# Low parts of seven weight slabs made by VectorE instead of GpSimd in a hybrid decoder layer

## The diff under test

The constant from which GpSimd makes no low parts moves from WO + 3 to MO, and the half slab of GpSimd at the border falls away. VectorE gets seven more calls of `shared_rest`, for MO to MO + 3 and WO to WO + 2, each a subtraction of 128 x 1024 values placed between the other work of its program. For WO + 3 its subtraction grows from 128 x 512 to 128 x 1024. TensorE now waits for these slabs on VectorE's semaphore.

```diff
-SHARED_FROM, POOL_PIECE = WO + 3, 2
+SHARED_FROM, POOL_PIECE = MO, 2
...
 def pool_tiles(step):
 
-    return KD if step < SHARED_FROM else 4 if step == SHARED_FROM else 0
+    return KD if step < SHARED_FROM else 0
...
                 take(MQ + 2)
+                shared_rest(PLACE[MO])
                 dve.wait_ge(states_in, 16)
                 sum_weights(0)
                 window_copy(2)
                 window_norm(3)
                 weigh_scores(2)
                 take(MQ + 3)
+                shared_rest(PLACE[MO + 1])
                 sum_weights(1)
                 weigh_scores(3)
                 window_copy(3)
+                shared_rest(PLACE[MO + 2])
                 sum_weights(2)
                 sum_weights(3)
                 floor_of(0)
                 split_mix(0)
                 split_mix(1)
+                shared_rest(PLACE[MO + 3])
                 divisor(0)
                 split_mix(2)
                 split_mix(3)
                 scale_head(0)
+                shared_rest(PLACE[WO])
                 floor_of(1)
                 divisor(1)
                 mix_head(0)
                 scale_head(1)
                 mix_head(1)
+                shared_rest(PLACE[WO + 1])
                 floor_of(2)
                 divisor(2)
                 split_mix(H)
...
                 split_mix(H + 2)
                 split_mix(H + 3)
+                shared_rest(PLACE[WO + 2])
```

## The program it belongs to

```python
proj = x @ w_in
h = mlstm_chunkwise(q, k, v, i_pre, f_pre, ...)            # 4 heads of 128
h = h * rsqrt(mean(h * h, -1) + NORM_EPS)
h_ml = h * ml_g * sigmoid(mo)                              # mo: the output gates
x = layer_norm(ALPHA * x + concat([h_ml, h_swa]) @ w_out)
gate, up = split(x @ w_ffn_in)
x = layer_norm(ALPHA * x + (silu(gate) * up) @ w_ffn_out)
```

## The kernel as it stood

| | before |
|---|---|
| median of 3 runs | 523.67 us (520.77 to 523.91) |
| the profiled execution's own time | 523.49 us |
| its span on the slowest core | 521.7 us (cores: 517.7 to 521.7) |
| granted TensorE clock, share of full speed | 0.992 to 0.995 |
| TensorE busy | 507.1 us (97%) |
| VectorE busy | 300.8 us (58%) |
| ScalarE busy | 204.8 us (39%) |
| GpSimd busy | 90.4 us (17%) |
| share of TensorE in the chain that ended last | 87% |
| share of VectorE in it | 5% |

### Its profile

One profiled execution on the slowest core, in us unless ns is written; L12 is line 12 of the kernel. 1 busy time (PEld: TensorE's weight loads), 2 busy tenths in 40 slices (PEclk: granted clock), 3 DMA queues, 4 the chain that ended last, 5 costly groups with the idle time before them and its releaser, 6 DMA issues.

```text
span 521.7 us, 9153 instructions; the slowest of 8 cores (517.7 to 521.7 us)
## 1 busy us (share of the span) xinstructions
PE 507.1 (97%) x3750; PEld 478.4 (92%) x3750; DVE 300.8 (58%) x581; ACT 204.8 (39%) x338; POOL 90.4 (17%) x126
## 2 busy tenths in 40 slices
PE   9999999999999999999999999999999999999991
PEld 7799898988998999988989999999899999999991
DVE  3613212213212482385879787898798898656645
ACT  4621222021102312074455665445465464544423
POOL 0200000000000744243854102012111110000004
PEclk9999999999999999999999999999999999999997
DMA  8942205303310044147232454357645555666622
GB/s 223 297 123 82 82 2 153 107 24 84 122 41 0 1 123 122 41 143 195 90 102 83 161 163 161 122 167 214 190 160 196 169 194 167 181 169 183 185 91 82
DMA packets 26097, 67.79 MB, mean 130 GB/s; under 512 B 4146, under 2 KB 8488, under 8 KB 25928
## 3 DMA queue, kind: packets, MB, share of 16 engines
q1 hardware_dynamic: 26056, 67.21, 42.4%
HBM read 63.88 MB, written 3.44 MB: 129 GB/s over the span
## 4 chain that ended last, share of the span: by engine, by line
PE 87%; DVE 5%; DMA 4%; ACT 2%; issue 1%; SPq 0%; DVEq 0%; ACTq 0%
PE psum L693 17%; PE psum L694 16%; PE psum L695 16%; PE psum L674 5%; PE psum L676 5%; PE psum L675 5%; PE psum L658 5%; PE psum L659 5%; PE psum L660 5%; PE psum L734 2%; DMA raw<-in_wF 2%; DMA wkraw<-in_wK 2%; DVE dsq L1465 1%; PE psum L808 1%; PE psum L819 1%
## 5 line engine op out<-in xcount | busy, mean ns | idle before, releaser
L1032 ACT ACTIVATE whi<-raw 128x1024 fp32r<-128x1024 f32 (+1 forms) x90 | 93.5, 1041 | 103.4 <-DMA raw<-in_wF 48.8
L1574 DVE TENSOR_TENSOR wlo<-raw,whi 128x1024 fp32r<-128x1024 f32 (+2 forms) x74 | 87.7, 1186 | 36.8 <-ACT whi L1032 36.4
L693 PE MATMUL psum<-xgh,whi 128*128 128x262 f32 x352 | 100.6, 286 | 1.6 <-DVE wlo L1574 1.5
L694 PE MATMUL psum<-xgl,whi 128*128 128x262 f32 x352 | 99.9, 284 | 0.0
L695 PE MATMUL psum<-xgh,wlo 128*128 128x262 f32 x352 | 99.8, 284 | 0.0
L539 POOL TENSOR_TENSOR wlo<-raw,whi 128x256 fp32r<-128x256 f32 x70 | 56.4, 840 | 197.2 <-ACT whi L1032 197.2
L693 PEld LDWEIGHTS psum<-xgh,whi 128*128 128x128 f32 x352 | 66.4, 189 | 2.7 <-issue 2.2
L694 PEld LDWEIGHTS psum<-xgl,whi 128*128 128x128 f32 x352 | 66.6, 189 | 0.0
L695 PEld LDWEIGHTS psum<-xgh,wlo 128*128 128x128 f32 x352 | 66.4, 189 | 0.0
L676 PE MATMUL psum<-wvh,xl 128*128 128x256 f32 x224 | 63.4, 283 | 0.0
L674 PE MATMUL psum<-wvh,xh 128*128 128x256 f32 x224 | 63.3, 283 | 0.0
(11 more groups left out here) (333 smaller groups left out, 1028.8 us busy)
## 6 DMA issues: line engine op xcount, KB each, us to landing
raw<-in_wF SPq DMA_DIRECT2D x44, 512.0 KB, 4.3
raw<-in_w SPq DMA_DIRECT2D x16, 512.0 KB, 3.6
raw<-in_wA SPq DMA_DIRECT2D x14, 512.0 KB, 4.9
xraw<-in_xp SPq DMA_DIRECT2D x27, 256.0 KB, 4.5
raw<-in_wO SPq DMA_DIRECT2D x8, 512.0 KB, 4.2
raw<-in_w SPq DMA_DIRECT2D x8, 384.0 KB, 3.4
wvraw<-in_wV SPq DMA_DIRECT2D x4, 520.0 KB, 13.2
xo_raw<-in_xo SPq DMA_DIRECT2D x1, 1552.0 KB, 8.6
```

The source lines that it names most:

```text
L693: pe.matmul(out, a_hi, xhi[:, k], start=first, stop=False)
L694: pe.matmul(out, a_hi, xlo[:, k], start=False, stop=False)
L1032: copy = lambda dst, src, scale=1.0: nc.scalar.activation(dst, src, ACT.Copy, scale=scale)
L1574: return nc.vector.tensor_tensor(wlo[:, s % RAW_SLOTS, part], raw[:, s % RAW_SLOTS, part], whi[:, s % HI_SLOTS, part].bitcast(F32), ALU.su ...
```

## Expected

TensorE was taken to bound the kernel, with VectorE perhaps holding it up. About 1.4 us for the last `mixl`, 0 to 0.5 us for WO + 2, less a few tenths, gave +1 us: 524.6 us, range 521.5 to 527.5.

## On the chip

The kernel needs nearly the same time, 0.35% more.

The changed kernel takes 525.39 us (median of 21 runs), the kernel before 522.93 us (median of 21 runs). The ratio is 1.0035, with a 95% interval from 1.0019 to 1.0051: slower by 1.0 to 2.7 us. In 7 of the 21 runs after and in 4 of the 21 before one die ran at a lower clock; these are in the medians, but in no ratio, and without them the medians are 524.63 and 522.58 us.

What follows compares the result with a forecast made beforehand.

Steps and rivals of the forecast that it cites:

- route: VectorE's chain from the heads' reciprocals to the last `mixl`: slabs WO and WO + 1 make it and TensorE 1.4 us later.
- 1.4 us and 0 to 0.5 us less a few tenths: Delay of the last `mixl` and TensorE, plus WO + 2 made right behind it, less idle time won elsewhere: +1 us.
- TensorE is idle for only 0.6 us: TensorE from 260 to 300 us: idle 0.28 and 0.29 us, so at most about 0.6 us to win.
- the few tenths of idle time won elsewhere: TensorE's idle time outside the delayed chain: a few tenths of a us won, subtracted from the predicted loss.
- the four slabs of the output gates fall into gaps of VectorE: First four slabs on VectorE: they fall where it has gaps, low parts ready before TensorE needs them.
- VectorE's small operations stretch while GpSimd subtracts: VectorE, 248 to 288 us: one multiplication took 0.42, then 1.00 us; GpSimd's silence removes 4 to 5 us of stretching.
- the prediction charged 8.6 us: VectorE's added load: seven subtractions of about 1.23 us, 8.6 us, besides half of one more for WO + 3.
- 2.5 less 1.1 us: Chain from reciprocals to last `mixl`: slabs WO and WO + 1 add 2.5 us, about 1.1 us of stretching leaves.
- WO + 2 was given 0 to 0.5 us: Slab made right behind the last `mixl`, 1.2 us, while TensorE finishes the pair of products: costs 0 to 0.5 us.

## Afterwards

### Why the prediction was right in its size and wrong in its route

The terms of this part: a slab is 128 x 1024 weights, and its low part is what one subtraction of VectorE or GpSimd makes of it; MO to MO + 3 are the slabs of the output gates, WO to WO + 3 the first output slabs. The mark is TensorE's first product for the scores of the sample tokens, and the stretch is the time on one core from the mark to the first feed-forward product: 86.24 us before, 87.54 us after. A head norm begins with TensorE's product that sums the squares of one head's values.

- Main cause. TensorE loses 1.2 us in two waits of the head norms. They come from one subtraction of 1.14 us, that of slab WO, which VectorE does between the first head's scaling and the second head's divisor. VectorE has no gap there, ScalarE's root waits for the divisor, the next head's squares stand behind the root on ScalarE, and TensorE's head norms of the third and fourth head, which start 0.66 and 1.18 us later than before, wait for them (0.49 and 0.16 us of shown idle time). With this one subtraction moved ahead of the first head's reciprocal, into 1.37 us of idle time, the stretch took 86.39 us instead of 87.54 (86.24 before), and the kernel ran at 1.0001 times the time before (0.9985 to 1.0018).
- The prediction said +1 us, to 524.6 us with a range from 521.5 to 527.5. Measured were 525.39 us, +1.30 us in the stretch and +1.0 to +2.7 us for the kernel. It lies in the range. The mean span of a core is 1.35 us longer, so no loss beyond the stretch is shown; the rest of the 1.8 us at the middle of the interval is within the spread of the slowest core. The prediction's own terms, 1.4 us and 0 to 0.5 us less a few tenths, add up to 1.1 to 1.6 us if those are 0.3 us, and the measured stretch lies inside; the +1 us named as their sum is just below it.
- It said that TensorE is idle for only 0.6 us in the 40 us around the change, so that there is little to win. Nothing was won at all, but it took "the few tenths of idle time won elsewhere" off the sum: over the same 314 products, the two rows below, the idle time rose from 0.57 to 1.26 us. (The stretch grew by 1.30 us; the rest does not show as idle time, as the ends of products are modelled in the profile.)
- It said that the four slabs of the output gates fall into gaps of VectorE. Right: the first reciprocal starts 50.24 us behind the mark in both kernels. With all but WO and WO + 1 on VectorE the stretch took 86.36 us, 0.12 us more than before; with these two alone of the seven on VectorE it took 87.4 us on six of the eight cores.
- It said that VectorE's small operations stretch while GpSimd subtracts, and that 4 to 5 us of this go away. The direction holds, the size was too small. The two rows below, before and after, reach from 25.0 us behind the mark to the first sum of an output slab. They hold the same 314 products of TensorE and 7 more operations of VectorE, its seven slabs. These are 8.0 us (7 times 1.14, the distance from the start of one to that of the next operation; the prediction charged 8.6 us, by the 1.23 us that a row shows), yet VectorE is busy for only 1.40 us more, so by this estimate about 6.6 us of stretching went. The columns are the length, the busy us of TensorE, its weight loads, VectorE, ScalarE and GpSimd, each with its instructions, the clock, the DMA share and GB/s:

```profile
246.63:289.63 43.00, 42.43 (x314) 38.26 (x310) 35.99 (x78) 23.18 (x52) 25.25 (x35) 1.00 0.29 92
```

```profile
248.95:293.25 44.30, 43.04 (x314) 38.21 (x310) 37.39 (x85) 22.81 (x50) 5.44 (x7) 1.00 0.27 86
```

- The Trainium skill, page SBUF — State Buffer, section Who interferes with whom, says that a VectorE instruction with two inputs in SBUF contends with a GpSimd instruction that reads SBUF, and that the order of issue decides which of the two is blocked. The traces agree with the first half: the two-input operations fell from 1.00 and 0.95 us to 0.43 and 0.42 us when GpSimd fell silent, and work put back on GpSimd, with a result that nobody reads, brought 0.96 us back. No run here varied the order of issue. The page Perfetto Trace Analysis of the Trainium skill, section Optimizing Scalar/DVE Operations, warns that offloading work from one of these two engines to the other might not help. The traces agree, seen from the other side: when 8.0 us of slabs came back from GpSimd, VectorE's busy time rose by 1.40 us only.
- The step that failed is the route: "That makes the last `mixl`, and TensorE with it, about 1.4 us later." The `mixl` are the low parts of the heads' results, which the first output products read. The last one did come later, by 1.0 us (it ended 67.7 instead of 66.7 us behind the mark), but TensorE's delay arose some 10 us earlier, at the head norms, and the weight load's wait for `mixl` fell from 0.4 to 0.2 us. The prediction did not look at the head norms. Before, the squares were there 0.54 us ahead of the third head's norm and only 0.05 us ahead of the fourth's. The route that it named was the second in line: before, TensorE already stood idle for 0.17 us at this `mixl`, so by my estimate it alone would have cost about 1.0 us. That both routes start from the same slab, and are nearly as long, is why the size came out right by the wrong route.
- The terms: it gave WO and WO + 1 together 2.5 less 1.1 us. Measured, as the delay of the next reciprocal, are 1.14 us for WO and 0.04 us for WO + 1: the 1.1 us of stretching that went on this chain lay where VectorE now does WO + 1, as GpSimd's four pieces used to run there. WO + 2 was given 0 to 0.5 us and cost 0.1 us.

### What to carry to other kernels

An engine that takes its work in order, busy 80% on the mean, can have room for a whole slab at one line and none 3.7 us later. So ask of each place who waits for the operation behind it, through every engine down to the one that bounds the kernel, and not only for the end of the chain. Compare a small loss by the distance between two marks on each core: here it was 1.30 us, and 15 of the 16 cores agreed within 0.04 us in one run of each kernel, where the total time needed 21 runs of each to give 1.0 to 2.7 us. A gap that is too short before the change may be long enough behind it: the one ahead of the first reciprocal grew from 0.51 to 1.37 us as GpSimd fell silent, and then took a slab of 1.14 us at next to no cost. And when work moves from GpSimd to VectorE, charge VectorE with the difference to what it already pays for running beside GpSimd.

### What the runs showed of the hardware

In the first rows below, the stretching goes by where the operands lie. In the kernel before, GpSimd ran four pieces from 276.44 us, for 3.00 us (its timeline):

```profile
276.44 3.00 POOL L539 TENSOR_TENSOR wlo<-raw,whi 128x256 fp32r<-128x256 f32 x4 [4.49 <-ACT whi L1032]
```

and VectorE ran meanwhile (its timeline):

```profile
275.45 1.78 DVE L1465 RECIPROCAL dsq<-dsq 128x260 f32<-128x260 f32 x1
277.26 0.49 DVE L1466 SCALAR_TENSOR_TENSOR mix<-psum,gml,dsq 128x260 f32<-128x260 f32 x1
277.85 1.00 DVE L1475 SCALAR_TENSOR_TENSOR mix<-gate,mix 128x260 f32<-128x260 f32 x1
278.77 0.95 DVE L1453 TENSOR_TENSOR dsq<-dsq,em 128x260 f32<-128x260 f32 x1
```

The reciprocal, with one operand in SBUF, takes 1.78 us and the scaling, whose other large operand is in PSUM, 0.49 us, both as without GpSimd. Only the operations with two large operands in SBUF are longer, by 0.5 to 0.6 us. Small operations pay as much. An addition of 4 x 4 values, of two heads, just before and just after GpSimd began four pieces at 263.16 us:

```profile
262.70 0.14 DVE L1415 TENSOR_TENSOR dsum<-dsum,dcy 4x4 f32<-4x4 f32 x1
...
264.68 0.69 DVE L1415 TENSOR_TENSOR dsum<-dsum,dcy 4x4 f32<-4x4 f32 x1
```

Two large operands are not the whole condition: in the same place a multiplication of 128 x 4 values by one factor for each partition (TENSOR_SCALAR) took 0.22 us and then 0.77 us.

The reverse shows in the run in which GpSimd had work that nobody reads, the same four subtractions seven times. They took 4.1 to 4.9 us in the three cases in which VectorE started a slab beside them, and 3.2 to 3.6 us in the other four.
